# Packing 32 routed experts into 23 blocks instead of 26, with one result scatter each, and a fourth expert loaded early

**Trace summary.** How to read it: one execution, slowest core, us unless ns; L and a number is a source line. 1 busy time by engine, 2 the same in 40 slices (tenths; PEclk the granted TensorE clock), 3 DMA queues, 4 the chain that set the end, 5 groups by cost and what they waited for, 6 DMA issues and landing times. The chain is left out here.

```text
span 1323.6 us, 17591 instructions
## 1 busy us (share of the span) xinstructions
PE 1214.4 (92%) x6500; PEld 697.1 (53%) x6501; DVE 685.7 (52%) x1321; ACT 359.0 (27%) x787; POOL 214.8 (16%) x247
## 2 busy tenths in 40 slices
PE   4999999999969978899999998999949998999985
PEld 1555555555535556566777675555524444444442
DVE  1245544455448866467767764555534444443433
ACT  1122222222223442465555552333300000000000
POOL 0000000000000002443343330011121122222222
PEclk9999999999979989799999999899969999989998
DMA  8721121111158852221110022542279999999942
GB/s 362 279 65 49 47 64 40 56 52 32 49 143 296 306 202 65 85 57 29 29 29 1 2 105 89 191 183 96 75 279 392 359 378 360 376 318 362 359 153 34
DMA packets 94525, 213.40 MB, mean 161 GB/s; under 512 B 22369, under 2 KB 56403, under 8 KB 79090
## 3 DMA queue, kind: packets, MB, share of 16 engines
q1 hardware_dynamic: 86290, 195.05, 40.3%
q0 software_dynamic: 8160, 17.34, 5.3%
HBM read 186.60 MB, written 35.71 MB: 168 GB/s over the span
## 5 line engine op out<-in xcount | busy, mean ns | idle before, releaser
L2321 PE MATMUL g_GU<-w_gu,g_xT 128*128 128x512 f32 (+1 forms) x432 | 156.7, 598 | 2.1 <-DVE g_xT L2526 1.4
L1887 PE MATMUL f_C<-first_region,oT 128*128 128x512 f32 x256 | 115.8, 606 | 0.0
L441 PE MATMUL U<-region,b_hT 128*128 128x512 f32 x256 | 112.3, 592 | 0.0
L2321 PEld LDWEIGHTS g_GU<-w_gu,g_xT 128*128 128x128 f32 (+1 forms) x432 | 61.3, 170 | 81.8 <-issue 81.0
L1696 DVE TENSOR_TENSOR_SCAN region<-region,early 128x128 f32<-128x128 f32 (+7 forms) x64 | 87.5, 1387 | 3.8 <-POOL region L1510 3.6
L2336 PE MATMUL g_Y<-w_down,g_hT 128*128 128x512 f32 (+1 forms) x216 | 83.6, 616 | 0.5 <-issue 0.5
L441 PE MATMUL b_UL<-region,b_hT 128*128 128x384 f32 (+1 forms) x256 | 76.0, 457 | 3.3 <-DMA region<-w_in 3.3
L1887 PEld LDWEIGHTS f_C<-first_region,oT 128*128 128x128 f32 x256 | 48.3, 194 | 54.6 <-issue 54.5
L441 PEld LDWEIGHTS U<-region,b_hT 128*128 128x128 f32 x256 | 47.6, 190 | 54.1 <-issue 54.0
L2530 DVE TENSOR_TENSOR g_sig<-g_GU,g_sig 128x256 f32<-128x256 f32 x26 | 11.0, 423 | 125.4 <-ACT g_sig L2498 125.3
L1564 PE MATMUL e_Z<-first_region,region 96*128 96x512 f32 (+3 forms) x192 | 74.4, 515 | 0.5 <-ACT region L1658 0.5
(11 more groups left out here) (466 smaller groups left out, 2126.1 us busy)
## 6 DMA issues: line engine op xcount, KB each, us to landing
w_gu<-w_gate SPq DMA_DIRECT2D x27, 1024.0 KB, 12.5
w_gu<-w_up SPq DMA_DIRECT2D x27, 1024.0 KB, 24.4
w_down<-w_down SPq DMA_DIRECT2D x27, 1024.0 KB, 19.5
region<-w_ada SPq DMA_DIRECT2D x16, 1024.0 KB, 5.3
region<-w_in SPq DMA_DIRECT2D x3, 2048.0 KB, 17.3
first_region<-w_gate SPq DMA_DIRECT2D x5, 1024.0 KB, 13.4
first_region<-w_up SPq DMA_DIRECT2D x5, 1024.0 KB, 21.1
first_region<-w_down SPq DMA_DIRECT2D x5, 1024.0 KB, 23.1
```

Source lines behind the costliest of these rows:

```text
L441: end = nc.tensor.matmul(dst[0:T, 0:c1 - c0], lhsT=hT[:, k, 0:T], rhs=g.w_in[:, k, c0:c1], start=k == 0, stop=k == KD - 1)
L1887: end = nc.tensor.matmul(C[n % 2][:, c * 512:(c + 1) * 512], lhsT=g.oT[:, k, i * P:(i + 1) * P], rhs=wo[:, k, c * 512:(c + 1) * 512], star ...
L2321: end = nc.tensor.matmul(GU[h * n:h * n + n, :], lhsT=xT[:, k, h * n:h * n + n], rhs=wgu[s][:, :, k, :], start=k == 0, stop=k == KD - 1, t ...
```

**Old kernel.**

| | before |
|---|---|
| median of 3 runs | 1324.39 us (1323.01 to 1332.36) |
| the profiled execution, its own time | 1325.32 us |
| its span in the trace | 1323.6 us |
| PE busy | 1214.4 us (92%) |
| DVE busy | 685.7 us (52%) |
| POOL busy | 214.8 us (16%) |
| mean granted TensorE clock | 0.956 |
| moved by DMA | 213.40 MB, mean 161 GB/s |

**Computes.**

```python
g_sel = jnp.argmax(g_logits, axis=-1)
...
e_in = jnp.take_along_axis(e_logits, g_sel[:, None, None], axis=1)[:, 0]
top_v, top_i = lax.top_k(e_in, TOP_K)
w2 = jax.nn.softmax(top_v, axis=-1) * p_g
idx = g_sel[:, None] * EXP_PER_GROUP + top_i
...
a = jnp.einsum('sd,edf->sef', hs, w_gate)     # 32 experts, 1024 -> 256
b = jnp.einsum('sd,edf->sef', hs, w_up)
act = jax.nn.silu(a) * b * gates[:, :, None].astype(a.dtype)
return jnp.einsum('sef,efd->sd', act, w_down) # 256 -> 1024
...
x = x + gt_m[:, None, :] * hier_moe(h2, w_rg, b_rg, w_re, b_re, w_gate, w_up, w_down)
```

**Modification.** The first expert of each of the four groups (0, 8, 16, 24) takes a fixed place. The other 28 are ranked within two halves of 14: groups ranked first and last by their token sum form one half, the two middle ones the other. Block shapes: four fixed and the first of each half have 128 rows; ranks 1 to 8 of each half have 96 rows, four experts in three blocks (three take 96 rows of a block each, the fourth 32 rows in each of the three); ranks 9 to 13 have 64 rows, one of each half in a block. Since experts in one block are always of different groups, no token stands twice in it, and its result is one scatter. That makes 23 blocks. A fourth slot for early weights lies where the attention output `oT` was, whose layout is turned to be free by tiles; the load of the third expert moves from after the last projection to after tile 6, that of the fourth takes its place. Two row buffers, `hT` and `y` move into retired tensors.

```diff
-FIXED, SINGLE = 3, 20
+FIXED = 4
+RANKS = EPG * 2 - FIXED // 2
+WHOLE, THREE = 1, 9
...
-                nc.scalar.activation(g.oT[:, p::PAIRS, t * P:(t + 1) * P], O[:, 0:2 * P].rearrange("p (a t) -> p a t", a=2),
+                nc.scalar.activation(g.oT[:, t, p::PAIRS, :], O[:, 0:2 * P].rearrange("p (a t) -> p a t", a=2),
...
-                if n in (1, 2):
-                    load_gate_up(nc, io, g, sp, n - 1, n - 1, g.wgu_in[n - 1])
-                    load_down(nc, io, g, sp, n - 1, n - 1, g.wd_in[n - 1])
+                if n in (1, 2, 6):
+                    q = min(n - 1, 2)
+                    load_gate_up(nc, io, g, sp, q * EPG, q, g.wgu_in[q])
+                    load_down(nc, io, g, sp, q * EPG, q, g.wd_in[q])
             sp.wait_ge(pr_mm, NT)
-            load_gate_up(nc, io, g, sp, 2, 2, g.wgu_in[2])
-            load_down(nc, io, g, sp, 2, 2, g.wd_in[2])
+            load_gate_up(nc, io, g, sp, 3 * EPG, 3, g.wgu_in[3])
+            load_down(nc, io, g, sp, 3 * EPG, 3, g.wd_in[3])
...
             step(V.tensor_tensor(count[:], R[:, 2 * NE:3 * NE], first_row[:], ALU.subtract))
+            groups = lambda ap: ap.rearrange("p (a e) -> p a e", e=EPG)
+            step(V.tensor_reduce(gsum[:], groups(count[:]), AX.X, ALU.add))
+            step(V.scalar_tensor_tensor(gsum[:], gsum[:], float(NG), idx[:, 0:NG], ALU.mult, ALU.add))
+            step(V.tensor_tensor(gkey[:], gsum[:].unsqueeze(1).broadcast_to([P, NG, NG]),
+                                 gsum[:].unsqueeze(2).broadcast_to([P, NG, NG]), ALU.is_gt))
+            step(V.tensor_reduce(grank[:], gkey[:], AX.X, ALU.add))
+            step(V.scalar_tensor_tensor(grank[:], grank[:], -float(NG - 1), grank[:], ALU.add, ALU.mult))
             step(V.scalar_tensor_tensor(key[:], count[:], float(NE), idx[:], ALU.mult, ALU.add))
+            sortable = groups(key[:])[:, :, 1:]
+            step(V.scalar_tensor_tensor(sortable, grank[:].unsqueeze(2).broadcast_to([P, NG, EPG - 1]), -SIDE / 2.0, sortable,
+                                        ALU.mult, ALU.add))
...
 def expert_blocks():
-    blocks = [(r,) for r in range(FIXED)]
-    single, paired = list(range(FIXED, SINGLE)), list(range(SINGLE, NE))
-    n = len(paired) // 2
-    for i in range(n):
-        blocks.append(tuple(paired[2 * i:2 * i + 2]))
-        blocks += [(r,) for r in single[i * len(single) // n:(i + 1) * len(single) // n]]
-    return blocks
+    busy = lambda r: FIXED + r
+    calm = lambda r: FIXED + RANKS + r
+    def whole(p):
+        return [(p, 0, P, 0)]
+    def halves(p, q):
+        return [(p, 0, P // 2, 0), (q, 0, P // 2, P // 2)]
+    def four_in_three(three, shared):
+        w = 3 * P // 4
+        return [[(p, 0, w, 0), (shared, i * DEC, DEC, w)] for i, p in enumerate(three)]
+    single = [whole(p) for p in (busy(0), calm(0))]
+    paired = [halves(busy(r), calm(r)) for r in range(THREE, RANKS)]
+    fours = []
+    for r in range(WHOLE, THREE, 4):
+        fours.append(four_in_three([busy(r), busy(r + 1), busy(r + 2)], calm(r + 3)))
+        fours.append(four_in_three([calm(r), calm(r + 1), calm(r + 2)], busy(r + 3)))
+    blocks = [whole(p) for p in range(FIXED)] + paired[0:3] + single[0:1] + fours[0] + fours[1] + single[1:2] + fours[2]
+    return blocks + paired[3:4] + fours[3] + paired[4:5]
...
-        xg = g.xg + [m.sb(f"g_xg{r}", [P, D]) for r in range(2, ROWSETS)]
+        xg = g.xg + [g.early[:, 0:D], g.sample_region]
...
         def slots_of(b):
-            return [place[b, h] % SLOTS for h in range(len(blocks[b]))]
+            unit = min(n for _, _, n, _ in blocks[b])
+            return [place[p] for p, _, n, _ in blocks[b] for _ in range(n // unit)]
...
             def list_in(b):
-                n = P // len(blocks[b])
-                for h, r in enumerate(blocks[b]):
-                    sp.dma_start(li[b][h * n:h * n + n, :], g.list_dram[bass.ds(expert(r) * REGION, n), :]
-                                 ).then_inc(li_in[b], 16)
-                    if h:
-                        sp.dma_start(second[b][:], g.list_dram[bass.ds(expert(r) * REGION, n), :]).then_inc(li_in[b], 16)
+                for r, row, n, at in blocks[b]:
+                    src = g.list_dram[bass.ds(expert(r) * REGION + row, n), :]
+                    sp.dma_start(li[b][at:at + n, :], src).then_inc(li_in[b], 16)
...
+            for b in range(2, NB):
+                list_in(b)
+                for p, _, _, _ in blocks[b]:
+                    if first_block[p] == b and b >= FIXED:
+                        weights(p)
...
             def results_out(b):
                 pool.wait_ge(y_done, b + 1)
                 if b:
-                    pool.wait_ge(st_y, 16 * scatters_ahead[b])
-                if b not in second:
-                    scatter(y[:, b % 2, :], li[b], st_y)
-                    return
-                scatter(y[0:HALF, b % 2, :], li[b][0:HALF], st_y)
-                pool.wait_ge(st_y, 16 * scatters_ahead[b] + 16)
-                scatter(y[HALF:, b % 2, :], second[b], st_y)
+                    pool.wait_ge(st_y, 16 * b)
+                scatter(y[:, b % 2, :], li[b], st_y)
```

More of the change, by code:

```diff
@@ L1779, in phase_fr @@
         orderf = m.sb("f_orderf", [1, NE])
-        taken = m.sb("f_taken", [1, NE])
+        second_half = m.sb("f_second_half", [1, NE])
+        gsum = m.sb("f_gsum", [P, NG])
+        gkey = m.sb("f_gkey", [P, NG, NG])
+        grank = m.sb("f_grank", [P, NG])
+        ei = m.sb("f_ei", [NE, 1], I32)
         C = [m.ps(f"f_C{b}", [P, D]) for b in range(2)]
@@ L1797, in phase_fr @@
         HALVES = (slice(0, D // 2), slice(D // 2, D))
+        SIDE = 1 << 16
         block = stack.enter_context(nc.Block())
@@ L1843, in _ @@
                 sp.wait_ge(listed[b], 32 * len(range(b, NT, 2)))
-            for e in range(2):
-                sp.dma_start(g.li[e][:], g.list_dram[e * REGION:e * REGION + P, :]).then_inc(g.li_in[e], 16)
+            for b in range(2):
+                row = b * EPG * REGION
+                sp.dma_start(g.li[b][:], g.list_dram[row:row + P, :]).then_inc(g.li_in[b], 16)
         @block.gpsimd
@@ L1886, in project @@
                 for k in ks:
-                    end = nc.tensor.matmul(C[n % 2][:, c * 512:(c + 1) * 512], lhsT=g.oT[:, k, i * P:(i + 1) * P],
+                    end = nc.tensor.matmul(C[n % 2][:, c * 512:(c + 1) * 512], lhsT=g.oT[:, i, k, :],
                                            rhs=wo[:, k, c * 512:(c + 1) * 512], start=k == 0, stop=k == KD - 1)
@@ L2095, in constants @@
                 step(V.tensor_copy(cum[0:1, 0, :], first_row[0:1, :]))
[L2096 to L2099, removed]
+                step(V.tensor_scalar(ei[:], pair[0:NE, 0, 0, 0:1].bitcast(I32), EPG - 1, None, ALU.bitwise_and))
+                step(V.tensor_scalar(rank[:], ei[:], 0.0, None, ALU.is_equal))
+                step(V.tensor_scalar(free[:], ei[:], 0.0, None, ALU.is_gt))
+                step(V.tensor_scalar(base[:], pair[0:NE, 0, 0, 0:1], 1.0 / EPG, -float(FIXED), ALU.mult, ALU.add))
+                step(V.tensor_scalar(base[:], base[:], rank[:], float(FIXED), ALU.mult, ALU.add))
+                step(V.memset(second_half[:], 0.0))
+                step(V.memset(second_half[:, FIXED:FIXED + RANKS], float(SIDE // NE)))
+                step(V.memset(g.taken[:], P))
+                for first in (FIXED, FIXED + RANKS):
+                    step(V.memset(g.taken[:, first + WHOLE:first + THREE], 3 * P // 4))
+                    step(V.memset(g.taken[:, first + THREE:first + RANKS], P // 2))
             def residual(n):
@@ L2202, in _ @@
             step(V.tensor_tensor(count[:], R[:, 2 * NE:3 * NE], first_row[:], ALU.subtract))
+            groups = lambda ap: ap.rearrange("p (a e) -> p a e", e=EPG)
[5 more added lines that the diff above has]
+            step(V.scalar_tensor_tensor(grank[:], grank[:], -float(NG - 1), grank[:], ALU.add, ALU.mult))
             step(V.scalar_tensor_tensor(key[:], count[:], float(NE), idx[:], ALU.mult, ALU.add))
+            sortable = groups(key[:])[:, :, 1:]
+            step(V.scalar_tensor_tensor(sortable, grank[:].unsqueeze(2).broadcast_to([P, NG, EPG - 1]), -SIDE / 2.0, sortable,
+                                        ALU.mult, ALU.add))
             step(V.tensor_tensor(eq[0:NE], key[0:NE], g.ident[0:NE, 0:NE], ALU.mult))
             step(V.tensor_reduce(own[:], eq[0:NE], AX.X, ALU.add))
-            step(V.tensor_scalar(eq[0:NE, FIXED:], key[0:NE, FIXED:], own[:], None, ALU.is_gt))
-            step(V.tensor_reduce(rank[:], eq[0:NE, FIXED:], AX.X, ALU.add))
+            others = eq[0:NE, 0:NE - FIXED]
+            step(V.tensor_scalar(others.rearrange("p (a e) -> p a e", a=NG), groups(key[0:NE])[:, :, 1:], own[:], None,
+                                 ALU.is_gt))
+            step(V.tensor_reduce(rank[:], others, AX.X, ALU.add))
             step(V.tensor_scalar(rank[:], rank[:], free[:], base[:], ALU.mult, ALU.add))
@@ L2214, in _ @@
```

(104 more changed lines are left out.)

**Effect.** The kernel now needs 1.6% less time.

The changed kernel takes 1302.77 us (median of 4 runs, 1300.38 to 1303.44) against 1323.7 us (median of 4, 1317.50 to 1332.36): the ratio is 0.9844, with a 95% interval of 0.9818 to 0.9869. It is faster by 1.6%, some 21 us where 40 were forecast.

What follows compares the result with a forecast made beforehand. The scatter chain was taken as the bound: from 1042 us, 16 x 12.2 + 4 x 8.3 = 228 us gives 1270, plus 12 for late weights and 2 for ranking and four-way blocks: 1284 us, range 1266 to 1306, TensorE and DMA close below.

Steps and rivals of the forecast that it cites:

- the row of scatters: Expert stage: scatters into y, each started when the one before has landed; halves 7.8 to 11.5 us, a whole block about 10.2.
- nine scatters fewer: Expert stage, 32 scatters to 23: nearly 100 us of chain goes, well under half gained, as DMA and TensorE take over.
- 16 at 12.2 us and four at 8.3 us: Scatter chain from the fourth block's scatter at 1042 us: 228 us, giving 1270; 11 plus 1.2 each, last four 7 plus 1.3.
- 14 us for late weights and the longer ranking: Added to the scatter chain's 1270: perhaps 12 us for scatters awaiting late weights, 2 for longer ranking and four-way blocks.
- TensorE's own end at 1262 us: Expert stage limit below the scatters: 981 + 23 x 11.5, then the last down product and scatter, about 1262 us.
- the end of the weight stream near 1260 us: Expert stage DMA limit: about 80 MB after 1034 us at 350 to 364 GB/s ends near 1260 us.
- some 15 us behind it: After the weight stream's end near 1260 us, some 15 us more for the last block.
- the expert moved ahead of the stage: One expert's weights, 3 MB, some 8 us at 364 GB/s, move ahead of the expert stage.
- a wait at the front, for another reason: Stage front: pairs use two experts in 11.5 us, more than DMA can bring, which may cost a wait; no size given.
- experts with more than their 96 or 64 rows: Expert stage, strongest slower case: two take unoverlapped passes of some 35 us each, ending about 1350 us; slower by over 1% 0.06.

**Why the forecast had the direction right and twice the size.**

The forecast was 1284 us, the changed kernel takes 1302.8. The main cause, outright: the change took the expert stage from 26 blocks to 23 and from 32 scatters to 23, which lets TensorE and the row of scatters finish earlier. It leaves the same weights, 3 MB an expert, to be streamed: the last of them landed at 1282.6 us before and at 1271.0 us after the change. The kernel went from 1323.7 to 1302.8 us and stopped there because of the stream: with only half the bytes of each load into a used weight slot it takes 1274.4 us, and TensorE has no gap between 1000 and 1250 us. The kernel before with half the bytes takes 1302.0 us. The gain would be 27.6 us if the stream did not bind; the full stream lets 21 through.

- The forecast said that before the change the row of scatters, each waiting for the one before to land, ended last, and that nine scatters fewer matter. This held: with 23 blocks kept, but nine results scattered in two parts again, the kernel takes 1317.0 us, so 14 of the 21 us go (15 by the ratios to the kernel before). The rest is not split further by a run. The row of scatters held the kernel before only beside the full stream: with half the bytes, still 26 blocks and 32 scatters, it falls to 1302.0 us, and TensorE has no gap from 1000 to 1250 us.
- It said that scatters would still end last after the change: 16 at 12.2 us and four at 8.3 us from 1042 us on, and 14 us for late weights and the longer ranking, 1284 us. This step failed. Scatters are no longer the limit: GpSimd's wait for landed scatters fell from 160.6 us (127.8 + 32.8) to 52.9 us, and they are 1.8% of the chain of waits from 940 us on. The time of one scatter was right (11 us forecast, a median of 10.9 from 1050 to 1250 us), but the gaps between them were misread: the rows of the trace before have 0.8 us from one landing to the next start, not 1.2 to 1.3, which is some 8 us over 20 scatters. The two middle sizes, 12 us for late weights and 2 for the rest, came from no row.
- It put TensorE's own end at 1262 us, with 11.5 us for a block. Mis-sized: with half the bytes, where TensorE sets the end, the span is 1272.5 us, and 22 blocks take 263.4 us from the first gate and up product (980.15) to the last (1243.58), 12.0 us each. A four-way block holds 96 rows of one expert and 32 of another and runs its products as four of 32 columns side by side; it takes 12.11 us against 11.41 for a block of one expert.
- It put the end of the weight stream near 1260 us and some 15 us behind it, 1275 us. Both terms were too small, by 11 and 13 us, and so this end lay beyond the 1284 us that the scatters gave. The stream: it counted about 80 MB after 1034 us, as if the expert loaded early were gone from there; the changed kernel moved 85.56 MB from 1034 to 1275 us, and its last weights landed at 1271.0 us. The steps behind it: with each block's token list loaded three blocks earlier and nothing else changed, TensorE starts the last gate and up product at 1270.2 us, after a wait of 1.2 us for its weights, and the span ends 28.4 us later, at 1298.6: 7.1 us for that product, 5.8 for gating, shares and the result of the block before, 6.1 for its scatter, 9.4 for the last scatter with its issue. The forecast counted one block's steps behind the stream, but the two last scatters follow one another.
- It said that the expert moved ahead of the stage takes some 8 us off the stream. This failed. It took 2.5 us off the time by the medians (4 by the ratios), with overlapping intervals: with the third expert's load put back to its late place the kernel takes 1305.3 us. A slot filled early is a slot that cannot be filled at the start of the stage: with four of six full, two experts are loaded there at once instead of three, and the next wait until a block has ended. So from 970 to 1034 us the changed kernel moved 19.1 MB where the kernel before moved 22.2, and the DMA engines stand at 82% between 1000 and 1050 us, where they had 99%. The forecast named a wait at the front, for another reason, but charged nothing for it.
- It named experts with more than their 96 or 64 rows as the way to a slower kernel. That did not come: the trace has 23 gathers and 23 scatters.

What the trace after seems to say is not the cause. In its chain of waits token lists land 10 to 24 us after their issue, behind weights, and TensorE waits 27.3 us for gathers, 19.3 of them inside the stage. Loading each block's list three blocks earlier takes that wait away, and the kernel still takes 1300.2 us (ratio to before 0.9834, against 0.9844): TensorE waits 20 us ahead of its gate and up products instead. The DMA engines were 95 to 102% busy from 1100 to 1250 us in the changed kernel, and 94 to 98% in the kernel before.

With the lists ahead all transfers together move 377 GB/s from 1050 to 1150 us, and 378 without, so their order changed nothing in the rate. In the changed kernel, from 1050 to 1250 us, the packets of SyncE's queue took 77.0% of the time of the 16 DMA engines and those of GpSimd's gathers and scatters 22.3%, together all of it. This agrees with the Trainium skill, page "DMA: Bandwidth & Descriptors", section "Issuing engines are not separate DMA queues", by which the transfers of every issuing engine run on the same 16 DMA engines and interleave.

The four-way block's extra 0.7 us has two candidates, four times as many product instructions and the changes between 32-column products and full-width transposes. The rows part them roughly: the products take 0.26 us more (7.00 and 3.57 us against 6.87 and 3.44), the transposes, as many as before, some 0.4 us more (1.09 and 0.43 us against 0.89 and 0.21). The Trainium skill, page "TensorEngine Tiling (Array Packing)", section "Key Properties", says that a change of the tiling mode drains TensorE, and the trace fits it: the eight transposes behind a four-way product take 1.09 us, behind a whole one 0.89. No run changes the one without the other.

Open: whether a seventh weight slot or another order of the blocks would keep the stream fuller in its first 50 us. Neither was tried.

**What to carry to other kernels.**

When TensorE, a serial row of scatters and the weight stream all lie within a few per cent of each other, work out the end of each with its tail, down to the last landing, and forecast the latest; packing the work tighter shortens two of them and leaves the bytes of the third. A wait that the trace names may be only the place where a full DMA stream shows: take it away and see whether it comes back under another name, and halve the bytes to see what the stream costs, with all that it slows. An earlier load counts only as far as the engines find something else to fetch in the time that it frees; if it fills a slot that would have been filled then, they do not.

**What the runs showed of the hardware.**

- Four float32 products of 32 columns side by side run at nearly the rate of one of 128: 64 matmuls in 7.00 us against 16 in 6.87 us.
- In the changed kernel's chain of waits token lists of at most 1 KB landed 10.6 to 24.2 us after their issue, with weight loads issued ahead of them on the same queue; at the start of the stage, with none under way, one took 1.7 us. From 1050 to 1250 us the median of the 0.8 KB lists was 17.8 us, and with half the bytes of each reload 4.0 us.
- While weights streamed, a scatter (second halves left out) landed in a median of 10.3 us in the kernel before, and in 8.0 us with half the bytes of each reload (both from 1050 to 1250 us).
- After 4.6 us of idle time TensorE's eight transposes took 1.97 us against 1.16 without a pause, and the granted clock was 0.90 over 1200 to 1250 us, where TensorE stood idle for 9.5 us, a mix of its two levels (1.2 and 2.4 GHz), against 1.00 with half the bytes and no pauses. With the lists ahead, a gate and up product took 8.54 us after 6.5 us of idle time, against 7.00 without. The waits for the stream thus cost more than their own length.
